# The down weights of the next expert move from SyncE's queue to ScalarE's in a mixture-of-experts kernel

## The diff under test

`load_dn` takes the engine that issues. SyncE still issues the down weights of expert 0 and all gate/up weights, and its wait for the end of `down` is gone from `refill`. In the loop ScalarE issues the two transfers of the down weights of expert e+1, at the end of its work for expert e, behind the copies of the result of `down` and behind the work of late blocks. Its loop is cut by one turn, and the last two experts are written out, so that the last one issues no load. The final norm's weights, which SyncE loads at the end, now wait for the first quarter of the last `up`.

```diff
+        def load_dn(engine, e):
+            for r in range(2):
+                engine.dma_start(dn[:, 4 * r:4 * r + 4], w_down[bass.ds(e, 1), 4 * r * P:4 * (r + 1) * P, :]
+                             .rearrange("o (k p) n -> p (o k) n", p=P)).then_inc(sem(f"ld_dn{r}"), 16)
...
-            load_dn(0)
+            load_dn(sp, 0)
...
-            def refill(e, p, up_too=True):
+            def refill(e, p):
...
-                sp.wait_ge(sem("y_mm"), e + 1)
-                sp.sem_inc(sem("late_released"), 1)
-                with sp.If(later):
-                    sp.wait_ge(sem("late_y_mm"), sp.snap(blocks))
+                    sp.wait_ge(sem("late_h_mm"), sp.snap(blocks))
                     sp.sem_inc(sem("late_released"), 1)
-                load_dn(e + 1)
+                for r in range(KD // 2):
+                    sp.wait_ge(sem("h_mm"), KD // 2 * e + (r + 1))
+                    load_gu(e + 2, p, (r,))
...
-            refill(E - 2, 0, up_too=False)
+            sp.wait_ge(sem("h_mm"), KD // 2 * (E - 1) + 1)
...
+            def expert(i, p, last=False):
...
+                act.wait_ge(sem("y_mm"), e + 1)
+                act.activation(ysb[SLOTS * p:SLOTS * (p + 1), 0], ps[0:SLOTS, 2, :], ACT.Copy)
+                act.activation(ysb[SLOTS * p:SLOTS * (p + 1), 1], ps[SLOTS:P, 2, :],
+                               ACT.Copy).then_inc(sem("y_ready"), 1)
+                with act.If(later):
+                    late_down(act.snap(blocks))
...
+                if not last:
+                    load_dn(act, e + 1)
+
+            with expert_loop(act, 0, E // 2 - 1) as i:
                 for p in range(2):
...
+                    expert(i, p)
+            for p in range(2):
+                expert(E // 2 - 1, p, last=(p == 1))
```

More of the change, by code:

```diff
@@ L355, in load_gu @@
                                  .rearrange("o (k p) n -> p (o k) n", p=P)).then_inc(sem(f"ld_gu{p}_{r}"), 16)
[L357 to L360, removed]
             sp.wait_ge(sem("do_evac"), KD)
@@ L396, in refill @@
                                 sp.reg_add(blocks, blocks, 1)
-                    if up_too:
-                        sp.wait_ge(sem("late_h_mm"), sp.snap(blocks))
-                        sp.sem_inc(sem("late_released"), 1)
[L400 to L403, removed]
-                sp.wait_ge(sem("y_mm"), e + 1)
-                sp.sem_inc(sem("late_released"), 1)
-                with sp.If(later):
-                    sp.wait_ge(sem("late_y_mm"), sp.snap(blocks))
+                    sp.wait_ge(sem("late_h_mm"), sp.snap(blocks))
                     sp.sem_inc(sem("late_released"), 1)
-                load_dn(e + 1)
+                for r in range(KD // 2):
+                    sp.wait_ge(sem("h_mm"), KD // 2 * e + (r + 1))
+                    load_gu(e + 2, p, (r,))
             with expert_loop(sp, 0, E // 2 - 1) as i:
@@ L638, in _ @@
             act.wait_ge(sem("routed"), 1)
-            with expert_loop(act, 0, E // 2) as i:
-                for p in range(2):
[L641 to L669, removed]
@@ new lines, in expert @@
+            def expert(i, p, last=False):
+                e = 2 * i + p
+                act.wait_ge(sem("clamped"), e + 1)
+                act.activation(actb, tmp, ACT.Sigmoid, scale=ALPHA).then_inc(sem("sig"), 1)
+                act.wait_ge(sem("x_gathered"), e + 2)
+                act.wait_ge(sem("xg_mm"), e + 1)
+                act.activation(xt, ps[:, 3, :], ACT.Copy).then_inc(sem("xt_ready"), 1)
+                act.wait_ge(sem("t_mm"), e + 1)
+                act.activation(actT, heads(0, P, P), ACT.Copy).then_inc(sem("gt_ready"), 1)
+                if p:
+                    act.activation(gT, ps[:, 1, 0:N], ACT.Copy).then_inc(sem("gt_ready"), 1)
+                later = act.value_load(flags[0:1, bass.ds(e * LATER, 1)], min_val=0, max_val=1)
+                with act.If(later):
+                    late_up(act.snap(blocks))
+                act.wait_ge(sem("y_mm"), e + 1)
+                act.activation(ysb[SLOTS * p:SLOTS * (p + 1), 0], ps[0:SLOTS, 2, :], ACT.Copy)
+                act.activation(ysb[SLOTS * p:SLOTS * (p + 1), 1], ps[SLOTS:P, 2, :],
+                               ACT.Copy).then_inc(sem("y_ready"), 1)
+                with act.If(later):
+                    late_down(act.snap(blocks))
+                    act.reg_add(blocks, blocks, 1)
+                    more = act.value_load(flags[0:1, bass.ds(e * LATER + 1, 1)], min_val=0, max_val=1)
+                    with act.If(more):
+                        with act.Fori(1, LATER) as b:
+                            f = act.value_load(flags[0:1, bass.ds(e * LATER + b, 1)], min_val=0, max_val=1)
+                            with act.If(f):
+                                m = act.snap(blocks)
+                                late_up(m)
+                                late_down(m)
+                                act.reg_add(blocks, blocks, 1)
+                if not last:
+                    load_dn(act, e + 1)
```

## The program it belongs to

```python
D_MODEL = 1024; N_EXPERTS = 32; TOP_K = 4; D_FF = D_MODEL
...
    def expert_block(args):
        xe, e = args
        gu = xe @ w_gate_up[e] + b_gate_up[e]          # w_gate_up[e]: 1024 x 2048
        gt, up = jnp.split(gu, 2, axis=-1)
        gt = jnp.minimum(gt, SWIGLU_LIMIT)
        up = jnp.clip(up, -SWIGLU_LIMIT, SWIGLU_LIMIT)
        act = (up + 1.0) * (gt * jax.nn.sigmoid(SWIGLU_ALPHA * gt))
        return act @ w_down[e] + b_down[e]             # w_down[e]: 1024 x 1024
...
    y = yb[slot].reshape(N, TOP_K, D)
    return jnp.einsum('nk,nkd->nd', gate.astype(y.dtype), y)
```

## Baseline

| | |
|---|---|
| Time, median of 3 runs | 1472.78 us (1467.16 to 1473.17) |
| Span of the profiled execution | 1469.6 us |
| TensorE busy (matmul) | 1355.2 us, 92% |
| VectorE busy | 487.8 us, 33% |
| ScalarE busy | 216.7 us, 15% |
| Moved by DMA | 445.24 MB, mean 303 GB/s |
| of that on SyncE's queue (q1) | 435.64 MB |
| Mean granted TensorE clock | 0.954 |

### Profiler output for the unedited kernel

How to read it: one execution, slowest core, us unless ns; L and a number is a source line. 1 busy time by engine, 2 the same in 40 slices (tenths; PEclk the granted TensorE clock), 3 DMA queues, 4 the chain that set the end, 5 groups by cost and what they waited for, 6 DMA issues and landing times.

```text
span 1469.6 us, 17321 instructions
## 1 busy us (share of the span) xinstructions
PE 1355.2 (92%) x6202; PEld 621.0 (42%) x6203; DVE 487.8 (33%) x1237; ACT 216.7 (15%) x364; POOL 51.8 (4%) x50
## 2 busy tenths in 40 slices
PE   6997998998979999999999999999899998999895
PEld 4775766896443333333333333333333333333331
DVE  2597636333554123222322132132122221221223
ACT  2111152210021101111110111111101111010102
POOL 5302001000000000000000000000000000000000
PEclk9999998987978999999999999999999999999898
DMA  9748312013469899999987999999999999999731
GB/s 228 184 137 89 100 58 58 1 58 130 175 256 421 358 416 417 419 418 417 417 345 291 418 418 418 418 416 418 420 418 416 418 418 418 417 417 418 293 128 36
DMA packets 83066, 445.24 MB, mean 303 GB/s; under 512 B 6400, under 2 KB 7312, under 8 KB 50048
## 3 DMA queue, kind: packets, MB, share of 16 engines
q1 hardware_dynamic: 79600, 435.64, 75.7%
q0 software_dynamic: 2720, 7.13, 1.9%
q10 hardware_dynamic: 720, 2.12, 0.6%
HBM read 440.47 MB, written 4.39 MB: 303 GB/s over the span
## 4 chain that ended last, share of the span: by engine, by line
PE 72%; DMA 21%; DVE 3%; issue 1%; ACT 1%; SPq 0%; ACTq 0%; DVEq 0%
PE ps L1052 20%; DMA arena<-in_w_down 19%; PE ps L1066 15%; PE ps L710 10%; PE ps L1026 5%; PE ps L1073 4%; PE ps L927 2%; DMA arena<-in_w_main 2%; PE ps L920 1%; PE ps L814 1%; PE ps L749 1%; PE ps L694 1%; PE ps L847 1%; PE ps L838 1%; PE ps L1034 1%
## 5 line engine op out<-in xcount | busy, mean ns | idle before, releaser
L1052 PE MATMUL ps<-arena 128*64 128x512 f32 (+1 forms) x2176 | 463.8, 600 | 0.0
L1066 PE MATMUL ps<-arena 128*64 128x512 f32 (+1 forms) x1088 | 255.5, 622 | 32.6 <-DMA arena<-in_w_down 21.1
L1052 PEld LDWEIGHTS ps<-arena 128*64 128x64 f32 (+1 forms) x2176 | 153.9, 137 | 290.9 <-issue 285.6
L1537 DVE TENSOR_SCALAR arena<-ps 128x512 f32<-128x512 f32 (+1 forms) x34 | 23.5, 692 | 645.4 <-PE ps L1052 645.4
L710 PE MATMUL ps<-arena 128*128 128x320 f32 x576 | 159.1, 439 | 15.1 <-DMA arena<-in_w_main 9.5
L1066 PEld LDWEIGHTS ps<-arena 128*64 128x64 f32 (+1 forms) x1088 | 77.4, 141 | 194.8 <-issue 161.0
L710 PEld LDWEIGHTS ps<-arena 128*128 128x128 f32 x576 | 110.9, 193 | 63.0 <-issue 18.2
L1026 PE MATMUL ps<-arena 128*64 128x512 f32 (+3 forms) x420 | 104.4, 615 | 6.7 <-DVE arena L1514 6.7
L1552 DVE TENSOR_TENSOR arena<-arena,ps 128x512 f32<-128x512 f32 (+1 forms) x114 | 73.0, 681 | 59.0 <-PE ps L1073 58.4
L1073 PE MATMUL ps<-arena 128*128 128x512 f32 (+3 forms) x228 | 87.7, 610 | 5.2 <-ACT arena L633 1.4
L643 ACT ACTIVATE arena<-arena 128x512 f32<-128x512 f32 x32 | 20.2, 631 | 438.4 <-DVE arena L1537 438.4
(11 more groups left out here) (286 smaller groups left out, 1006.3 us busy)
## 6 DMA issues: line engine op xcount, KB each, us to landing
arena<-in_w_gate_up SPq DMA_DIRECT2D x128, 2048.0 KB, 24.5
arena<-in_w_down SPq DMA_DIRECT2D x64, 2048.0 KB, 20.7
arena<-in_w_main SPq DMA_DIRECT2D x40, 512.0 KB, 4.0
arena<-in_w_merge_out SPq DMA_DIRECT2D x1, 3072.0 KB, 10.2
arena<-in_w_conv_out POOLq DMA_DIRECT2D x1, 2048.0 KB, 15.5
arena<-in_w_delta_out SPq DMA_DIRECT2D x1, 2048.0 KB, 8.4
out_delta_s<-arena POOLq DMA_DIRECT2D x1, 2048.0 KB, 19.6
arena<-in_xT SPq DMA_DIRECT2D x1, 1280.0 KB, 6.9
```

What stands on the lines that cost most here:

```text
L1052: m = pe.matmul(outs[q], tokens[:, k % 4, k // 4], w[:, k, q * 512:(q + 1) * 512], start=False, stop=(k == KD - 1))
L1066: m = pe.matmul(ps[slots * c:slots * (c + 1), 2, :], actT[:, k % 4, a:a + slots], dn[:, k, c * 512:(c + 1) * 512], start=(k == 0), stop=(k ...
```

## A guess before measuring

The prediction took the expert phase to be bound by the weight stream at 417 GB/s; 1473 us before plus 16 us (0.6 us for each of about 27 experts) gave about 1488 us, range 1450 to 1507.

## Timing with the edit

Slower: a run takes 5.4% more time than it did.

| | before | after |
|---|---|---|
| Time, median of 4 runs each | 1472.28 us (1467.16 to 1473.17) | 1551.62 us (1544.55 to 1557.97) |
| Ratio | | 1.0541, 95% interval 1.0502 to 1.0580: slower |
| Span of the profiled execution | 1469.6 us | 1542.7 us |

The account below looks back on a forecast made before the run.

Parts of the forecast that it names:

- The share of a third: On the transfer engines, 4 KB down rows taking turns with 8 KB gate/up rows get a third of the rate, 139 GB/s.
- The landing, 27.6 us after the last product: Second half of an expert's down weights: 0.9 MB alone, 3.3 MB at a third; lands 1.7 us later than 25.9.
- "Partly given back", 0.6 us for each of 27 experts: In the saturated stretches, the later landing is partly given back where the stream is behind; 0.6 us per expert remains, 16 us.
- the tail: End of the kernel, which waits for TensorE: forecast to stay as it was.
- The other side, about 1452 us with equal shares: Down weights come about 5 us sooner, removing most of TensorE's 21.1 us of waits; chance of faster 0.33.
- The issue 1.2 us later, behind ScalarE's copies: Down-weight loads are issued after ScalarE's two copies of 0.6 us, so some 1.2 us later.

## Looking back

### Why the prediction was wrong: the share was right, the late landing and its price were not

The forecast was 1488 us, within 1450 to 1507; it is 1551.62 us, 79 us more than before and not 16.

**Main cause.** With the down weights on a queue of their own, in 4 KB rows beside gate/up rows of 8 KB, they get a third of the transfer rate (139 of 419 GB/s while both queues flow, 1054 to 1075 us), land last in about every second expert, 29 to 32 us after their issue instead of 25.3, and leave the queues to run empty before TensorE's next products ask for more. For most of the phase the experts now go in pairs, an early one whose down weights are in time and a late one that waits for them; a pair took 64.5 us where its 25.17 MB need 60.4 at 417 GB/s. With the row sizes made equal and all else as in the change, the kernel took 1462.28 us (down rows of 8 KB) and 1475.19 us (gate/up rows of 4 KB) instead of 1551.62; the 8 KB down rows on the one queue of before took 1463.82. So the unequal rows on two queues are shown as the cause; how much of the loss goes to the gate/up loads that were asked for after the down weights is not shown.

**The share of a third: right.** The prediction drew it from the row sizes and from one store that ran beside loads at 107 GB/s. From 1054 to 1075 us both queues moved nearly the same number of packets, 751 and 736, and the bytes followed the rows, 5.89 and 2.92 MB; with 8 KB rows on both the numbers were 493 and 482, and the bytes 3.78 and 3.82 MB. The Trainium skill, page "DMA: Bandwidth & Descriptors", section "Queues, rings and completion order", says that each transfer engine goes round the queues that have work for it and changes only after a whole packet. The trace agrees on the turns, with the numbers just given; how many rows an engine takes in one turn is not shown.

**The landing, 27.6 us after the last product: too early.** That sum let the older gate/up weights be all landed and the down weights flow alone from their issue, for 0.9 MB. In the late expert of a pair the older weights had not landed: of the 8.4 MB asked for in the expert before, q1 had moved 6.19 MB from 1018 to 1045 us, and 2.2 MB were left. Issued at 1045.84 us, the down weights moved their first bytes at 1049.0; in these 3.2 us q1 moved 1.34 MB alone. Only then did they have the engines nearly to themselves for a while (1.25 MB from 1049 to 1054 us, beside 0.79 MB), and the rest went at a third. They landed 31.2 us after the last product. In the early expert of the pair, where the engines stood still at the issue (1018.41 us), the first bytes moved 1.0 us behind it, and the second half landed 23.8 us after the last product. So the start behind older loads is what the sum had put at nothing. The prediction also misread the landing before: the last product ended at 1299.65 us and the weights landed at 1326.05, 26.4 us later and not 25.9, so its own sum gave 1.2 us more and not 1.7.

**"Partly given back", 0.6 us for each of 27 experts: the term that failed.** The prediction priced a late landing at a part of its delay, 16 us in all (1473 and 16 make 1489; it says 1488). That holds only as long as the gate/up queue has work behind the landing. It has little: both queues end within about 4 us of each other, and the next loads wait for products that TensorE can't do yet; from 1080.7 to about 1084 us nothing moved. In a pair the landing was once late by 4.8 us (31.2 against 26.4), and the pair took 64.5 us instead of 60.2: of 4.8 us, 4.3 stayed, 2.15 for each expert instead of 0.6. From the up product of the first expert with a late block to that of the last one there are twenty experts (1346 up matmuls in both traces, 64 for each expert and 64 for the late block). Their starts in the chains of waits, before and then after (start us, us, what):

```profile
742.15 13.73 PE ps L1052 x64
...
1360.32 13.73 PE ps L1052 x64
```

```profile
769.05 13.74 PE ps L1050 x64
...
1434.66 13.74 PE ps L1050 x64
```

These twenty took 618.2 us before and 665.6 us after, 47.4 more, or 2.4 for each. The first ten are 26.9 us later at their end (769.05 against 742.15). 26.9 and 47.4 make 74.3 us, the whole growth of the span (73.1); the tail stayed within about 1 us, as forecast.

**The clock: left out.** At twelve of its 15 waits for the down weights TensorE stood idle for 4.0 to 7.5 us, and the 16 matmuls behind each took 5.1 to 6.0 us where they took 3.68; one of them (start us, us, what, and in brackets the idle time before it):

```profile
1076.71 5.74 PE L1064 MATMUL ps<-arena 128*64 128x512 f32 x16 [5.46 <-DMA arena<-in_w_down]
```

Behind this wait the granted clock is 0.50 (1076.7 to 1079.5 us), the lower of its two levels, 1.2 GHz. This is time on the path, and its end falls where the queues are already empty. All down products together took 10.7 us more, a seventh of the loss. The Trainium skill, page "TensorE: Matmul & The Clock Gate", section "What's actually happening", says that the throttled clock is the default and that activity lifts it; the trace agrees, with 0.50 after the wait (1076.7 to 1079.5 us) and 1.00 again from 1081.5 us.

**The other side, about 1452 us with equal shares: right in its condition, wrong in its gain.** With equal rows the down weights landed in time (5.3 us of waits in all, instead of 76.5 with the change and 21.1 before), but the time was 1462.28 us, as on one queue. Taking off the waits does not take off as much time: ahead of the same product TensorE's waits for ScalarE grew from 9.9 us before to 17.5, and from 800 to 900 us it was busy 95.80 us with the transfer engines full at 422 GB/s, as it had been busy 96.10 us before.

**The issue 1.2 us later, behind ScalarE's copies: wrong.** The issue is not later; the first bytes are, as told above. The second transfer was issued 1.1 us after the end of the product on SyncE (1299.65 to 1300.74 us) and 1.0 us after it on ScalarE (1045.42 to 1046.38 us).

### What to carry to other kernels

Here, with the transfer engines full, a second queue gave no more rate; it only changed who is served first, and the stream with the smaller rows lost what the order of the one queue had given it. Before a stream is moved to its own queue, compare the row sizes of the two and work out from the smaller share when it lands; if it must land first, give it rows at least as long, or leave it in the queue whose order serves it. Ask also what is still outstanding at the issue, and what will be outstanding at the landing: here a load that landed last cost its delay, then the empty queue behind it, and a slow start of TensorE as well.

### What the runs showed of the hardware that was not expected

- The total rate goes with the size of the rows as well: 410 GB/s with all weight rows at 4 KB, 417 with 4 and 8 KB mixed, 422 with all at 8 KB, each from 800 to 900 us with the engines full (the mixed one on a single queue). In the first of these the gate/up transfers were also of 1 MB in place of 2, and what that alone does is not shown.
- A load issued while the engines were full moved its first bytes 3.2 us after its issue (1045.84 us), one issued while they stood still 1.0 us after it (1018.41 us).
- ScalarE's copies did not hold up its issues. Its timeline after shows each issue while a copy is under way (start us, us):

```profile
1082.50 0.59 ACT L645 ACTIVATE arena<-ps 64x512 f32<-64x512 f32 x1 [15.06 <-PE ps L1064]
1082.90 0.38 ACTq L312 DMA_DIRECT2D arena<-in_w_down  x1
1083.10 0.59 ACT L646 ACTIVATE arena<-ps 64x512 f32<-64x512 f32 x1
1083.44 0.40 ACTq L312 DMA_DIRECT2D arena<-in_w_down  x1
```
